# Attention head steps in another order between the projection's units, and TensorE's wait for the evicted projection bank behind the attention work

### Which function is being tuned?

```python
# 16 heads in 4 groups of 4 (G groups, R heads each); dk = 64, S = 256 tokens
s_c = einsum('bsgrd,bngd->bgrsn', q, kc) * scale + bias_c     # 15 compressed keys
p_c = softmax(where(valid_c, s_c, NEG_INF)) * any_c
o_c = einsum('bgrsn,bngd->bsgrd', p_c, vc)
o_s = ...   # softmax(q k_sel + bias) v_sel; all blocks are selected at this length
o_w = ...   # softmax(q k_win + bias) v_win; the window covers all tokens
o = gt[..., 0:1] * o_c + gt[..., 1:2] * o_s + gt[..., 2:3] * o_w
...
y = concatenate([rms_norm(y_lru, gnorm_lru), rms_norm(y_nsa, gnorm_nsa)])
h = h + rms_norm(y @ w_out, norm_mix_post)
```

### Which lines change?

On TensorE `gemm` waits for the evicted bank behind the attention step of its first unit, where it waited ahead of it. The generator `softmaxes` is split into functions, and all engines take them in another order: the scores of `w` 0 come with the compressed scores at a group's first head and those of `w` 1 at the second, and the next group's first head is turned in the step of the group's last head. VectorE copies a turned head between the bias and the maximum; ScalarE does a head's two copies ahead of the exponentials, and evicts a bank one unit later in its program, behind the high part of the next unit.

TensorE:

```diff
             def gemm(g, x, x_at=None, between=None):
-                for past in g.before:
-                    t.wait_ge(*evicted_by(past))
                 for j, part_ in enumerate(g.parts):
                     o = psum[:, g.banks[0], j * SEQ:(j + 1) * SEQ]
                     k_first, k_end = part_[0][1], part_[-1][1] + 8
                     for n, k0 in part_:
                         if between is not None:
                             next(between, None)
+                        if n == g.units[0]:
+                            for past in g.before:
+                                t.wait_ge(*evicted_by(past))
                         t.wait_ge(*lo_ready[n])
...
-            def softmaxes(g):
+            def score_compressed(g):
...
                     made.then_inc(cmp_scored, 1)
-                yield
-                for w, keys_ in enumerate((k_sel, k_win)):
-                    turn_ = 2 * g + w
-                    if turn_:
-                        t.wait_ge(biased0, turn_)
-                    for i in range(REP):
-                        made = mm(s0[:, i // 2, i % 2, :], head(q, g, i)[:, 0:P], half_of(keys_, i)[:, g, 0:P], True, True)
-                    made.then_inc(scored0, 1)
-                    if turn_:
-                        t.wait_ge(biased1, turn_)
-                    for i in range(REP):
-                        made = mm(s1[:, i // 2, i % 2, :], head(q, g, i)[:, P:SEQ], half_of(keys_, i)[:, g, :], True, True)
-                    made.then_inc(scored1, 1)
-                    yield
-                yield
+
+            def score(g, w):
+                keys_, turn_ = (k_sel, k_win)[w], 2 * g + w
+                if turn_:
+                    t.wait_ge(biased0, turn_)
+                for i in range(REP):
+                    made = mm(s0[:, i // 2, i % 2, :], head(q, g, i)[:, 0:P], half_of(keys_, i)[:, g, 0:P], True, True)
+                made.then_inc(scored0, 1)
+                if turn_:
+                    t.wait_ge(biased1, turn_)
+                for i in range(REP):
+                    made = mm(s1[:, i // 2, i % 2, :], head(q, g, i)[:, P:SEQ], half_of(keys_, i)[:, g, :], True, True)
+                made.then_inc(scored1, 1)
 
...
             def attention():
-                yield from softmaxes(0)
+                score_compressed(0)
+                score(0, 0)
+                yield
+                score(0, 1)
+                yield
+                yield
+                turn_head(0, 0)
+                yield
                 for g in range(NKV):
-                    following = softmaxes(g + 1) if g + 1 < NKV else iter(())
-                    turn_head(g, 0)
                     for i in range(REP):
-                        next(following, None)
+                        if g + 1 < NKV and i == 0:
+                            score_compressed(g + 1)
+                        if g + 1 < NKV and i < 2:
+                            score(g + 1, i)
                         if i + 1 < REP:
                             turn_head(g, i + 1)
+                        elif g + 1 < NKV:
+                            turn_head(g + 1, 0)
                         weigh_values(g, i)
                         yield
```

VectorE, whose functions hold the statements of the old generator (`shift_compressed` up to its first `yield`; `weigh_compressed`, `add_bias`, `take_max` and `weigh` below), unchanged but for the cut:

```diff
-            def softmaxes(g):
+            def shift_compressed(g):
...
                 made.then_inc(*up(cmp_shifted))
-                yield
+
+            def weigh_compressed(g):
...
                 made.then_inc(*up())
-                for w in range(2):
-                    mx, sm_ = st[:, 16 + 16 * w:24 + 16 * w], st[:, 24 + 16 * w:32 + 16 * w]
-                    turn_ = 2 * g + w
-                    if turn_ == 0:
-                        v.wait_ge(bias_in, 16)
-                    v.wait_ge(scored0, turn_ + 1)
-                    v.tensor_tensor(by_bank(p0[w]), s0, by_bank(bias[:, hs, P:SEQ]), ALU.add).then_inc(*up(biased0))
-                    v.wait_ge(scored1, turn_ + 1)
-                    v.tensor_tensor(by_bank(p1[w]), s1, by_bank(bias[:, hs, :]), ALU.add).then_inc(*up(biased1))
-                    v.wait_ge(*mine.now)
-                    v.tensor_reduce(mx[:, 0:4], p0[w], AX.X, ALU.max)
-                    v.tensor_reduce(mx[:, 4:8], p1[w], AX.X, ALU.max).then_inc(*up())
-                    v.wait_ge(*mine.now)
-                    v.tensor_scalar(mx, mx, -1.0, None, ALU.mult).then_inc(*up(neg_max))
-                    yield
-                    sm3 = sm_.rearrange("p (t h) -> p t h", t=TT)
-                    v.wait_ge(exp_done, turn_ + 1)
-                    v.reciprocal(sm_, sm_).then_inc(*up())
-                    v.wait_ge(*mine.now)
-                    v.tensor_tensor(sm3, sm3, gate_of[:, :, hs, 1 + w], ALU.mult).then_inc(*up(weights_made))
-                    v.wait_ge(*mine.now)
-                    v.tensor_tensor(p0[w], p0[w], sm_[:, 0:4].unsqueeze(2).broadcast_to([P, REP, P]),
-                                    ALU.mult).then_inc(*up(p0_scaled))
-                yield
+
+            def add_bias(g, w):
+                p0, p1, pc, st = buffers(g)
+                hs = slice(REP * g, REP * g + REP)
+                turn_ = 2 * g + w
+                if turn_ == 0:
+                    v.wait_ge(bias_in, 16)
+                v.wait_ge(scored0, turn_ + 1)
+                v.tensor_tensor(by_bank(p0[w]), s0, by_bank(bias[:, hs, P:SEQ]), ALU.add).then_inc(*up(biased0))
+                v.wait_ge(scored1, turn_ + 1)
+                v.tensor_tensor(by_bank(p1[w]), s1, by_bank(bias[:, hs, :]), ALU.add).then_inc(*up(biased1))
+
+            def take_max(g, w):
+                p0, p1, pc, st = buffers(g)
+                mx = st[:, 16 + 16 * w:24 + 16 * w]
+                v.wait_ge(*mine.now)
+                v.tensor_reduce(mx[:, 0:4], p0[w], AX.X, ALU.max)
+                v.tensor_reduce(mx[:, 4:8], p1[w], AX.X, ALU.max).then_inc(*up())
+                v.wait_ge(*mine.now)
+                v.tensor_scalar(mx, mx, -1.0, None, ALU.mult).then_inc(*up(neg_max))
+
+            def weigh(g, w):
+                p0, p1, pc, st = buffers(g)
+                hs = slice(REP * g, REP * g + REP)
+                sm_ = st[:, 24 + 16 * w:32 + 16 * w]
+                sm3 = sm_.rearrange("p (t h) -> p t h", t=TT)
+                v.wait_ge(exp_done, 2 * g + w + 1)
+                v.reciprocal(sm_, sm_).then_inc(*up())
+                v.wait_ge(*mine.now)
+                v.tensor_tensor(sm3, sm3, gate_of[:, :, hs, 1 + w], ALU.mult).then_inc(*up(weights_made))
+                v.wait_ge(*mine.now)
+                v.tensor_tensor(p0[w], p0[w], sm_[:, 0:4].unsqueeze(2).broadcast_to([P, REP, P]),
+                                ALU.mult).then_inc(*up(p0_scaled))
 
             def turn_head(g, i):
...
             def attention():
-                yield from softmaxes(0)
+                shift_compressed(0)
+                add_bias(0, 0)
+                take_max(0, 0)
+                yield
+                add_bias(0, 1)
+                take_max(0, 1)
+                weigh_compressed(0)
+                weigh(0, 0)
+                yield
+                weigh(0, 1)
+                yield
+                turn_head(0, 0)
+                yield
                 for g in range(NKV):
-                    following = softmaxes(g + 1) if g + 1 < NKV else iter(())
-                    turn_head(g, 0)
                     for i in range(REP):
-                        next(following, None)
+                        more = g + 1 < NKV
+                        if more and i == 0:
+                            shift_compressed(g + 1)
+                        if more and i < 2:
+                            add_bias(g + 1, i)
                         if i + 1 < REP:
                             turn_head(g, i + 1)
+                        elif more:
+                            turn_head(g + 1, 0)
+                        if more and i < 2:
+                            take_max(g + 1, i)
+                        if more and i == 1:
+                            weigh_compressed(g + 1)
+                        if more and 1 <= i < 3:
+                            weigh(g + 1, i - 1)
                         yield
```

ScalarE:

```diff
+            def evict_beside(g, o):
+                evict(g, o)
+                yield
...
-            def softmaxes(g):
+            def exp_compressed(g):
                 p0, p1, pc, st = buffers(g)
                 pcf = pc.rearrange("p t h n -> p (t h n)")
                 a.wait_ge(cmp_shifted, g + 1)
                 a.activation(pcf, pcf, ACT.Exp).then_inc(*up(cmp_exp))
-                yield
-                for w in range(2):
-                    mx, sm_ = st[:, 16 + 16 * w:24 + 16 * w], st[:, 24 + 16 * w:32 + 16 * w]
-                    a.wait_ge(neg_max, 2 * g + w + 1)
-                    for tile, pr in enumerate((p0[w], p1[w])):
-                        for i in range(REP):
-                            j = REP * tile + i
-                            made = a.activation(pr[:, i, :], pr[:, i, :], ACT.Exp, bias=mx[:, j:j + 1],
```

(78 more changed lines are left out.)

### Where does the old version spend its time?

The page is one execution under the profiler, slowest core; times in us unless marked ns, Lnnn a source line. Parts: engine busy times, 40 slices in busy tenths (PEclk is TensorE's granted clock), DMA queues, the critical chain, the costliest instruction groups (busy, mean ns, idle before and its releaser), DMA issues.

```text
span 3794.3 us, 51471 instructions
## 1 busy us (share of the span) xinstructions
PE 3400.6 (90%) x21172; PEld 3027.1 (80%) x21172; DVE 2337.0 (62%) x3143; ACT 1613.7 (43%) x2084; POOL 210.2 (6%) x125
## 2 busy tenths in 40 slices
PE   7778777999999978677777799999999999999998
PEld 7668566888888868576667698888888888888886
DVE  4364445654465444589974478987745566666664
ACT  3353333443444433343343334444444544444443
POOL 0010110000000000235420000000000000000000
PEclk9889899999999989789889899999999999999999
DMA  5734112555555545333222346666767776766663
GB/s 164 167 111 143 50 51 94 190 189 188 186 191 185 181 131 165 88 105 95 95 90 89 113 161 206 205 205 224 234 225 233 245 239 233 236 232 233 234 203 133
DMA packets 213202, 639.58 MB, mean 169 GB/s; under 512 B 36774, under 2 KB 57799, under 8 KB 210759
## 3 DMA queue, kind: packets, MB, share of 16 engines
q1 hardware_dynamic: 194064, 613.96, 50.1%
q10 hardware_dynamic: 18904, 22.34, 1.8%
HBM read 597.41 MB, written 38.80 MB: 168 GB/s over the span
## 4 chain that ended last, share of the span: by engine, by line
PE 77%; DVE 15%; ACT 4%; issue 1%; DMA 1%; ACTq 1%; POOL 0%; DVEq 0%; SPq 0%
PE psum L484 77%; DVE w_lo L1011 3%; DVE mixers L1370 1%; DMA raw<-in_w_in 1%; ACT w_hi L1805 1%; DVE mixers L1475 1%; DVE mixers L1452 1%; DVE xs L1044 1%; ACT mixers L1961 1%; DVE mixers L1457 1%; DVE x L1033 1%; PE psum L488 0%; ACT sq L1818 0%; DVE rstd L1027 0%; DVE mixers L1162 0%
## 5 line engine op out<-in xcount | busy, mean ns | idle before, releaser
L484 PE MATMUL psum<-x,w_hi 128*128 128x256 f32 (+2 forms) x8256 | 2253.0, 346 | 143.2 <-DVE w_lo L1011 91.9
L1011 DVE TENSOR_TENSOR w_lo<-raw,w_hi 128x1024 fp32r<-128x1024 f32 x1050 | 1327.7, 1266 | 1187.6 <-ACT w_hi L1805 1186.4
L1805 ACT ACTIVATE w_hi<-raw 128x1024 fp32r<-128x1024 f32 x1050 | 1109.0, 1058 | 1542.4 <-PE psum L484 1498.2
L484 PE MATMUL psum<-x,w_lo 128*128 128x256 f32 x6176 | 1755.8, 284 | 0.0
L484 PEld LDWEIGHTS psum<-x,w_hi 128*128 128x128 f32 (+1 forms) x8256 | 1450.8, 194 | 349.5 <-DVE w_lo L1011 90.5
L484 PEld LDWEIGHTS psum<-x,w_lo 128*128 128x128 f32 x6176 | 1191.8, 193 | 0.6
L484 PE MATMUL psum<-mlp_hidden,w_hi 128*128 128x512 f32 x1024 | 363.5, 398 | 0.0
L484 PE MATMUL psum<-expert_hidden,w_hi 128*128 128x512 f32 x1024 | 361.9, 397 | 0.0
L484 PE MATMUL psum<-expert_hidden,w_lo 128*128 128x256 f32 x1024 | 288.2, 281 | 0.0
L484 PE MATMUL psum<-mlp_hidden,w_lo 128*128 128x256 f32 x1024 | 288.2, 281 | 0.0
L484 PEld LDWEIGHTS psum<-expert_hidden,w_hi 128*128 128x128 f32 x1024 | 192.2, 188 | 47.5
(11 more groups left out here) (295 smaller groups left out, 2132.5 us busy)
## 6 DMA issues: line engine op xcount, KB each, us to landing
raw<-in_mlp_w SPq DMA_DIRECT2D x256, 512.0 KB, 3.7
raw<-in_peer_u SPq DMA_DIRECT2D x256, 512.0 KB, 4.2
raw<-in_peer_v SPq DMA_DIRECT2D x256, 512.0 KB, 4.1
raw<-in_w_in SPq DMA_DIRECT2D x128, 512.0 KB, 3.6
raw<-in_w_out SPq DMA_DIRECT2D x64, 512.0 KB, 3.5
raw<-in_ple_gate SPq DMA_DIRECT2D x32, 512.0 KB, 3.5
raw<-in_wq SPq DMA_DIRECT2D x32, 512.0 KB, 3.5
scratch_gelu<-expert_gelu SPq DMA_DIRECT2D x64, 256.0 KB, 2.2
```

The costliest lines, as they stand in the source:

```text
L484: return t.matmul(o, l, r, start=start, stop=stop)
L1011: v.tensor_tensor(lo, raw[:, m % SLOTS, 0:units[m][1]], hi.bitcast(F32), ALU.subtract).then_inc(*up(lo_made))
L1805: a.activation(halves_of(m)[0], raw[:, m % SLOTS, 0:units[m][1]], ACT.Copy).then_inc(*up(hi_made))
```

### How fast was the old version?

| | us |
|---|---|
| median of 3 runs | 3800.85 |
| lowest and highest | 3797.27 and 3802.2 |
| profiled execution, its own time | 3796.08 |
| span of its trace | 3794.3 |

### Faster or slower?

Run time went down by 0.7%.

| | before | after |
|---|---|---|
| median of 7 runs, us | 3800.85 | 3775.85 |
| lowest and highest, us | 3797.27 and 3812.2 | 3766.83 and 3784.89 |
| ratio of the times, 95% interval | | 0.993 [0.991, 0.995] |
| span of the profiled execution, us | 3794.3 | 3774.0 |

In the changed kernel L1881 is the eviction of the projection bank (before L1838), L2019 and L2020 ScalarE's copies of a turned head (L1973 and L1974), L2026 the copy of a head's result (L1980), L2009 the exponentials (L1961).

The account below looks back on a forecast made before the run. TensorE was taken as the busiest engine but not always the limit, waiting on ScalarE's order of work. Waits 11 us, clock 4 us and opening 4 us summed to 19 us, so 3782 us, between 3770 and 3794.

Parts of the forecast that it names:

- where the time is lost: Three head groups: TensorE idles 24.69 us, mostly from ScalarE's order: 16.0 us awaiting projection-bank evictions, 7.1 us head copies.
- The step that places it: Head groups: the eviction two units later still stands behind the second exponentials, leaving one wait of about 4 us per group.
- 11 us of waits: Three head groups: of 23.1 us of TensorE waits about 12 us stay, which gives 11 us.
- 4 us of clock: Three head groups: 101.31 us of work would take about 89 us at full clock; a third of the difference counted.
- its reason: Three head groups: TensorE's granted clock, 0.80 to 0.92 of full speed, should rise a little as idle time shrinks.
- The sum: Whole kernel: 11 us of waits, 4 us of clock and 4 us in the opening make 19 us, so 3782 us.
- the opening: Ahead of the head groups: first head turned a step earlier, saving about half of a 7.23 us wait, 4 us.
- 19 us: Whole kernel: the total gain forecast, giving 3782 us.
- The strongest rival: Head groups: serial chain through ScalarE, VectorE and GpSimd already sets 42 us; about 3801 us; within 0.2%: chance 0.1.

### Why was the prediction right, and what it had mis-sized?

**Right: where the time is lost.** The prediction said that TensorE, though the busiest engine, waits in the attention for things that ScalarE does only behind its exponentials: 23.1 us in three head groups for evictions of the projection bank and for head copies. After the change 9.5 us of these waits are left, one of 3.2 us per group, where 12 us, one of about 4 us per group, were forecast. The step that places it, behind the second exponentials, held as well.

**Mis-sized: the three head groups, by the clock most of all.** The forecast gave them 11 us of waits and 4 us of clock, 15 us; they became 27.5 us shorter (126.90 to 99.45 us). TensorE's idle time in them fell by 15.2 us (24.9 to 9.7 us), 13.6 us of it the waits named above. Its busy time fell by 12.2 us (101.97 to 89.75 us), about 2 us of it a value product that now comes behind these groups and some 10 us with the same work, at a mean granted clock of 0.88 before and 0.95 after. The prediction had reckoned that all of this work at full clock would be some 12 us shorter and had counted a third of that, 4 us, without a row for the third: this is the term that was furthest off. Nor does its reason, that the clock rises as the idle time shrinks, hold by itself: with the wait moved alone the idle time fell from 24.9 to 20.3 us and the clock from 0.88 to 0.77.

**Not seen: why the time could fall.** The sum looked at one engine's busy and idle time. A group's length is that of its serial chain through TensorE, ScalarE and VectorE, which the prediction named only as a way to be wrong. On it stood 16.0 us of TensorE before (of a group of 41.16 us) and 10.6 us after (of 33.85 us), because the next group's softmax now starts with the step that used to make the compressed scores alone, and because value products and turns run beside the exponentials. Much of what ran slowly before was on no chain, and the shorter chain and the TensorE time saved are two accounts of the same microseconds, not to be added; how much of the gain is the order itself and how much the clock, no run separates. A slow piece is left on it: the unit behind each wait of 3.2 us takes 4.62 to 4.64 us at a granted clock of 0.63, where a unit at 1.00 takes 2.88 us.

**Off: the opening.** Half of a 7.23 us wait was to go; that wait grew to 9.1 us. The opening is 6.4 us shorter for other reasons: a 6.1 us wait for GpSimd ahead of the first turn is gone, and one unit, some 3 us, is now done behind it. That unit and a value product come back as 5.6 us at the end, which the forecast left out. That 19 us came near 25 us is partly luck: the head groups gave 12.5 us and the opening 2.4 us more than forecast, and the end took 5.6 us back.

**The strongest rival, that the chain sets the length and the waits only change their names, holds for each part of the change by itself.** Its premise holds for the whole change as well, but not its forecast of 3801 us, because the two parts together shorten the chain. With the wait moved alone, the waits for the bank became waits for head copies (11.4 and 8.7 us in three groups), and the kernel was slower, 3807.09 us against 3798.97 us, ratio 1.0024 [1.0011, 1.0038]: TensorE's idle time in the three groups fell from 24.9 to 20.3 us, but 34 matmuls on the chain of a group, behind a gap of 3.3 us, ran at a granted clock of 0.50 and took 9.25 us instead of 5.13 us. In the kernel before the same matmuls ran at 1.00, though behind a gap of 2.4 us; why the clock differed is not shown. With the new order alone and the wait where it was, the kernel took 3796.37 us, ratio 0.9989 [0.9977, 1.0002], no difference that can be told: TensorE stood 5.2 us per group at the bank with the turn and the value product still to do, and 23.4 us of its work lay on the chain of a group.

**The main cause of the 25 us is thus the two together**: a head group's chain, four units long, went from 42.3 to 33.2 us in the mean because the softmax starts a step earlier while TensorE goes on with turns, scores and value products instead of standing at the bank. In one traced execution each, the attention was 28.2 us shorter with both, 6.9 us shorter with the order alone, 11.1 us longer with the wait alone. Within the order, the earlier place of the softmax weighs most: taking it back, with the first turn of the next group, made the attention 19.1 us longer (3789.93 us in all), putting ScalarE's exponentials ahead of the head copies again 10.0 us (3779.04 us). The medians of the whole kernel, 14.1 and 3.2 us above the changed kernel, give the same rank and smaller sizes. With the softmax later, TensorE's first stretch on the chain of one group took 14.3 us where the same pieces took 10.9 us before, at a granted clock of 0.50 and 0.74 behind a wait of 5.6 us, so its price is not that of the place alone. With the wait moved, the order as a whole is worth 39.4 us of attention (196.8 less 157.4 us); whether the prices of its parts add up, no run shows. Not tried by themselves were VectorE's head copy ahead of the maximum and ScalarE's eviction one unit later.

**The rest of the sum.** The two profiled spans differ by 20.3 us, not by 28.2 us, mainly because the compression of the keys, whose code did not change, took 43.14 us in one and 33.47 us in the other. It was long once more in another kernel with the new order and short in two others with most of it, so it is taken for scatter; a trace of the kernel before with the long compression is missing.

### What carries over to other kernels?

Where several in-order engines pass one piece of work around, sum what each has on the chain of a period, not the idle time of the busiest: a wait that is filled gains nothing if its work was waited for elsewhere. Let an engine do first, in each step, what another engine needs next (copies out of PSUM ahead of long exponentials), start the long chain in the first step that has its inputs, and put a wait right ahead of the one instruction that needs it. Try such parts together before judging one: here either half alone brought nothing or cost time, and a gap of TensorE that moves ahead of work on the chain can also cost that work its clock (9.25 us instead of 5.13 us for 34 matmuls).

### What did the runs show of the hardware that I had not expected?

- What an idle gap of TensorE costs did not follow from its length alone. In the kernel before, a gap of 5.2 us was followed by 5.30 us at a granted clock of 0.69, mostly on scores off the chain, and one of 2.4 us by 5.14 us at 1.00. With the wait moved, gaps of 2.7 and 3.3 us were followed by 8.6 us at 0.57 to 0.63 and 9.25 us at 0.50 to 0.51, the latter on the chain; with the new order alone a gap of 1.7 us was followed by 5.50 us at 0.63. The Trainium skill's page TensorE: Matmul & The Clock Gate, section HAM oscillation — how this bites in real kernels, tells of a kernel whose bursts of matmuls are shorter than the waits between them, so that each burst starts at the lower clock. The trace shows the lower clock also without that condition: the burst of 9.25 us is longer than the gap of 3.3 us ahead of it.
- The same 164 matmuls ahead of the attention took 32.7 to 33.5 us (granted clock 0.87 or 0.88) or 43.1 to 43.2 us (0.60), from one execution to another. Ten us of scatter in a kernel of 3.8 ms come from this one stage. Why the clock is lower in some executions, no run shows.
